# Eight-token score blocks by bands on VectorE in place of three score levels on TensorE

## The edit

Levels 0 to 2 no longer go through TensorE: their factors are not formed and there is no `consume` for them, but their running products (`SUF`, `PRE`) are still built, since levels 3 to 7 need them. In their place a block of eight tokens is handled as a diagonal and seven bands, one in each of the slots 0 to 7. Tokens are on partitions there. A band multiplies the carried queries with 1-f (`DT`), sums over the channels of each head, writes the four columns under a shifted unit matrix into `AD`, and, but for the last band, subtracts (q - q(1-f)) to carry the queries by the gate. GpSimd then moves the carried queries one partition down by a DMA of 127 partitions with 2 KB each, and the next band waits for it.

```diff
+L0 = 3
+NL = len(LEVELS) - L0
+BANDS = 2 ** L0
...
+        QD = at("QD", [P, 2, T], region_m)
+        QV = at("QV", [P, 2, T], region_m + 2 * T * 4)
...
 @block.gpsimd
...
+            for n in range(NP * (BANDS - 1)):
+                pool.wait_ge(band_ready, n + 1)
+                pool.dma_start(QV[0:P - 1, :, :], QD[1:P, :, :]).then_inc(band_moved, 16)
...
 def produce(n):
...
-                if m < P:
+                if L0 <= n and m < P:
                     q_right = ...
...
+                if n >= L0:
+                    dve.tensor_tensor(halves(KL[:, n % 2, :], m)[0], halves(K[:, :], m)[0], s_left,
+                                      ALU.mult).then_inc(level_ready, 1)
...
-            def diagonal(a):
-
-                dve.wait_ge(oml_loaded, 16)
-                row = OML[:, bass.ds(a * T, T)].unsqueeze(1).broadcast_to([P, 2, T])
-                dve.tensor_tensor(DT[:, :, :], DT[:, :, :], row, ALU.mult)
+            def band(a, j):
+
+                if j == 0:
+                    dve.wait_ge(oml_loaded, 16)
+                    row = OML[:, bass.ds(a * T, T)].unsqueeze(1).broadcast_to([P, 2, T])
+                    dve.tensor_tensor(DT[:, :, :], DT[:, :, :], row, ALU.mult)
+                    after()
+                else:
+                    dve.wait_ge(band_moved, 16 * ((BANDS - 1) * a + j))
+                q = GA[:, :, 0:T] if j == 0 else QV[:, :, :]
+                dve.tensor_tensor(QD[:, :, :], q, DT[:, :, :], ALU.mult)
                 after()
                 dve.tensor_reduce(ST[:, 20:24].rearrange("p (h b) -> p b h", b=2),
-                                  DT[:, :, :].rearrange("p b (h e) -> p b h e", h=2), AX.X, ALU.add)
-                after()
-
-            def diagonal_in():
-
-                eye = IDN[:, :].bitcast(U32).unsqueeze(1).broadcast_to([P, 4, P])
-                dve.copy_predicated(AD[:, :, :], eye, ST[:, 20:24].unsqueeze(2).broadcast_to([P, 4, P]))
+                                  QD[:, :, :].rearrange("p b (h e) -> p b h e", h=2), AX.X, ALU.add)
+                after()
+                if j < BANDS - 1:
+                    dve.tensor_tensor(QD[:, :, :], q, QD[:, :, :], ALU.subtract).then_inc(band_ready, 1)
+                eye = IDN[:, 0:P - j].bitcast(U32).unsqueeze(1).broadcast_to([P, 4, P - j])
+                dve.copy_predicated(AD[:, :, j:P], eye, ST[:, 20:24].unsqueeze(2).broadcast_to([P, 4, P - j]))
+                after()
...
 def attention(a, slot):                                   # VectorE
-                if slot == 1:
-                    diagonal(a)
-                    diagonal_in()
-                if 2 <= slot < 10:
+                if L0 + 2 <= slot < 10:
                     consume(a, slot - 2)
...
                 if slot < 8:
                     produce(slot)
+                if slot < BANDS:
+                    band(a, slot)
...
 def branch(...):                                          # VectorE, slot 14
                         dve.wait_ge(diag_gate, i + 1)
-                        dve.tensor_tensor(DT[:, :, :], DT[:, :, :], GA[:, :, 0:T], ALU.mult)
...
 def attention(a, c):                                      # TensorE
-                if (c % 2 == 0 and 4 <= c < 18) or c == 19:
+                if (c % 2 == 0 and 4 + 2 * L0 <= c < 18) or c == 19:
```

More of the change, by code:

```diff
@@ L196, in build @@
         XB = [b[:, 0:T] for b in (PS[1][:, 0, :], PS[1][:, 1, :], SC[0], SC[1], OB, SS)]
-        EPS_WRITTEN, IDN_WRITTEN, N_CONSTS = 1, 3, 35
+        EPS_WRITTEN, IDN_WRITTEN, N_CONSTS = 1, 3, 6 + 4 * (NL - 1) + 1
         raw_loaded = [sem(f"raw_loaded{i}") for i in range(RING)]
@@ L224, in build @@
         diag_gate = sem("diag_gate")
+        band_ready = sem("band_ready")
+        band_moved = sem("band_moved")
         x_turned = sem("x_turned")
@@ L497, in _ @@
             n_written = 6
-            for n, m in enumerate(LEVELS[:7]):
+            for n, m in enumerate(LEVELS[L0:7], L0):
                 for two in range(2):
@@ L507, in _ @@
                     n_written += 2
-            v = level_mask(7)
+            v = level_mask(7).rearrange("p (j r) -> p j r", r=BANDS)
             pool.affine_select(out=v, in_=v, compare_op=ALU.is_ge, fill=0.0, base=-1,
-                               pattern=[[1, P]], channel_multiplier=-1).then_inc(consts, 1)
+                               pattern=[[BANDS, P // BANDS], [0, BANDS]], channel_multiplier=-1).then_inc(consts, 1)
             pool.wait_ge(oml_copied, 1)
@@ L604, in branch @@
                         else:
-                            act.wait_ge(level_ready, 8 * a + 8)
+                            act.wait_ge(level_ready, NL * a + NL)
                         gates(i)
@@ L974, in produce @@
                 s_left, s_right = halves(SUF[:, :], m)
-                if m < P:
+                if L0 <= n and m < P:
                     q_right = QX[:, :, :].rearrange("p g (n two m) -> p g n two m", two=2, m=m)[:, :, :, 1, :]
-                if m < P:
                     for h in range(2):
                         side = KL[:, n % 2, (1 - h) * T:(2 - h) * T].rearrange("p (b n two m) -> p b n two m", b=2, two=2, m=m)[:, :, :, 1, :]
-                        op = dve.tensor_tensor(side, q_right[:, 2 * h:2 * h + 2],
-                                               p_right.rearrange("p (g n) m -> p g n m", g=4)[:, 2 * h:2 * h + 2], ALU.mult)
-                else:
+                        dve.tensor_tensor(side, q_right[:, 2 * h:2 * h + 2],
+                                          p_right.rearrange("p (g n) m -> p g n m", g=4)[:, 2 * h:2 * h + 2], ALU.mult)
+                elif m == P:
                     q_right = QX[:, :, :].rearrange("p (h two) x -> p h two x", two=2)[:, :, 1, :]
[L984 to L989, removed]
+                    dve.tensor_tensor(halves(KL[:, n % 2, :], m)[1], q_right, p_right, ALU.mult)
+                if n >= L0:
+                    dve.tensor_tensor(halves(KL[:, n % 2, :], m)[0], halves(K[:, :], m)[0], s_left,
+                                      ALU.mult).then_inc(level_ready, 1)
                 if m == T // 2:
@@ L1101, in branch @@
                     for c in (2 * slot, 2 * slot + 1):
-                        if a is not None and c == 2 * slot + 1 and 2 <= slot < 10:
-                            dve.wait_ge(level_done, 8 * a + slot - 1)
+                        if a is not None and c == 2 * slot + 1 and L0 + 2 <= slot < 10:
+                            dve.wait_ge(level_done, NL * a + (slot - L0 - 1))
                         if a is not None and c == 19:
@@ L1140, in branch @@
                             dve.tensor_copy(VEC0[0:KB, :], SS[0:KB, 0:P]).then_inc(oml_copied, 1)
+                            dve.memset(QV[:, :, :], 0.0)
                         dve.wait_ge(diag_gate, i + 1)
-                        dve.tensor_tensor(DT[:, :, :], DT[:, :, :], GA[:, :, 0:T], ALU.mult)
                     if slot == 15:
@@ L1520, in attention @@
             def attention(a, c):
-                if (c % 2 == 0 and 4 <= c < 18) or c == 19:
+                if (c % 2 == 0 and 4 + 2 * L0 <= c < 18) or c == 19:
                     n = 7 if c == 19 else (c - 4) // 2
-                    pe.wait_ge(level_ready, 8 * a + (n + 1))
-                    if n >= 2:
-                        pe.wait_ge(level_read, 8 * a + (n - 1))
+                    pe.wait_ge(level_ready, NL * a + (n - L0 + 1))
+                    if n >= L0 + 2:
+                        pe.wait_ge(level_read, NL * a + (n - L0 - 1))
                     if n == 7:
@@ L1538, in attention @@
                 if c == 19:
-                    pe.wait_ge(level_read, 8 * a + 7)
+                    pe.wait_ge(level_read, NL * a + (NL - 1))
                     turn(SC[0], [CS[:, b, :] for b in range(2)], scores_turned)
                 if c == 22:
-                    pe.wait_ge(level_read, 8 * a + 8)
+                    pe.wait_ge(level_read, NL * a + NL)
                     pe.wait_ge(scores_ready, a + 1)
```

## The program it belongs to

```python
u = rmsnorm(h, norm_w[layer])
proj = jnp.einsum('btd,dc->btc', u, w_in[layer])          # 256 x 4096 by 4096 x 24576, float32
...
f = lb + (1.0 - lb) * jax.nn.sigmoid(a_f)                 # gate of each token and key channel
log_f, k = jnp.log(f), 1.0 - f
# hgrn2_chunkwise, for each head, b = cumsum(log_f):
scores = jnp.einsum('bhtd,bhsd,bhtsd->bhts', qc, kc, jnp.exp(b_t - b_s))   # s <= t
o_intra = jnp.einsum('bhts,bhse->bhte', scores, vc)
...
z_a = jnp.einsum('btc,cd->btd', y_a, w_branch_a[layer])
```

## Where the time went without the edit

| what | value |
|---|---|
| time, median of 3 runs | 2803.79 us (2802.7 to 2804.0) |
| the profiled execution: its time, its span | 2802.33 us, 2800.6 us |
| TensorE (PE) busy | 2781.6 us, 99% of the span |
| VectorE (DVE) busy | 2209.1 us, 79% |
| ScalarE (ACT) busy | 1432.7 us, 51% |
| GpSimd (POOL) busy | 16.5 us, 1% |
| chain of waits that ended last | PE 98%, DVE 1% |
| `hi` (line 528), mean of one | 1060 ns |
| `lo` (line 850), mean of one | 1224 ns |

### One profiled run, no edit

One profiled execution on the slowest core, in us unless ns is written; L12 is line 12 of the kernel. 1 busy time (PEld: TensorE's weight loads), 2 busy tenths in 40 slices (PEclk: granted clock), 3 DMA queues, 4 the chain that ended last, 5 costly groups with the idle time before them and its releaser, 6 DMA issues.

```text
span 2800.6 us, 37150 instructions
## 1 busy us (share of the span) xinstructions
PE 2781.6 (99%) x12579; PEld 2308.7 (82%) x12579; DVE 2209.1 (79%) x2671; ACT 1432.7 (51%) x1670; POOL 16.5 (1%) x41
## 2 busy tenths in 40 slices
PE   8999999999999999999999999999999999999998
PEld 7888888888888888888888888888888888888886
DVE  6766766676678999999998778686878778886896
ACT  6443444444445656555555545454545445554554
POOL 2000000000000000000000000000000000000000
PEclk9999999999999999999999999999999999999999
DMA  7655555555556666666666666666666666666665
GB/s 241 206 178 174 185 180 177 175 182 183 177 178 195 202 201 199 210 203 199 201 201 217 201 215 213 199 217 192 216 212 211 204 209 217 233 215 221 226 214 199
DMA packets 417891, 565.56 MB, mean 202 GB/s; under 512 B 25857, under 2 KB 288642, under 8 KB 417666
## 3 DMA queue, kind: packets, MB, share of 16 engines
q1 hardware_dynamic: 417618, 563.25, 63.1%
q0 software_dynamic: 176, 1.06, 0.1%
HBM read 556.33 MB, written 7.87 MB: 201 GB/s over the span
## 4 chain that ended last, share of the span: by engine, by line
PE 98%; DVE 1%; DMA 0%; ACT 0%; DVEq 0%; issue 0%; SPq 0%; ACTq 0%
PE PS L1495 14%; PE PS L1497 14%; PE PS L1496 14%; PE QL L1628 13%; PE QL L1630 13%; PE QL L1629 13%; PE PS L1628 4%; PE PS L1630 4%; PE PS L1629 4%; PE QL L1535 1%; PE QL L1517 0%; DMA RP<-in_w_in 0%; DVEq L829 0%; PE PS L1517 0%; PE QL L1549 0%
## 5 line engine op out<-in xcount | busy, mean ns | idle before, releaser
L850 DVE TENSOR_TENSOR QS<-RP,QS 128x1024 fp32r<-128x1024 f32 x452 | 548.8, 1224 | 359.9 <-ACT QS L528 345.7
L528 ACT ACTIVATE QS<-RP 128x1024 fp32r<-128x1024 f32 x420 | 444.8, 1060 | 624.5 <-PE PS L1497 608.0
L1628 PE MATMUL QL<-QS,U 128*128 128x512 f32 x1566 | 610.1, 390 | 0.0
L1630 PE MATMUL QL<-QS,U 128*128 128x512 f32 x1566 | 609.3, 389 | 0.0
L1629 PE MATMUL QL<-QS,U 128*128 128x512 f32 x1566 | 609.2, 389 | 0.0
L1495 PE MATMUL PS<-QS,U 128*128 128x512 f32 x1276 | 505.1, 396 | 0.5 <-DVE QS L850 0.5
L1497 PE MATMUL PS<-QS,U 128*128 128x512 f32 x1276 | 497.1, 390 | 0.0
L1496 PE MATMUL PS<-QS,U 128*128 128x512 f32 x1276 | 496.9, 389 | 0.0
L644 ACT ACTIVATE QS<-QF 128x1024 fp32r<-128x1024 f32 (+1 forms) x266 | 263.2, 997 | 333.4 <-DVE QF L1173 203.8
L1630 PEld LDWEIGHTS QL<-QS,U 128*128 128x128 f32 x1566 | 293.9, 188 | 61.2
L1629 PEld LDWEIGHTS QL<-QS,U 128*128 128x128 f32 x1566 | 293.9, 188 | 60.7
(11 more groups left out here) (267 smaller groups left out, 3024.9 us busy)
## 6 DMA issues: line engine op xcount, KB each, us to landing
RP<-in_w_in SPq DMA_DIRECT2D x1024, 256.0 KB
RP<-in_w_in SPq DMA_DIRECT2D x256, 512.0 KB
RP<-in_w_out SPq DMA_DIRECT2D x128, 512.0 KB
RP<-in_w_branch_a SPq DMA_DIRECT2D x64, 512.0 KB
RP<-in_w_branch_b SPq DMA_DIRECT2D x64, 512.0 KB
XR<-in_x SPq DMA_DIRECT2D x16, 256.0 KB, 4.5
XS<-in_x SPq DMA_DIRECT2D x7, 512.0 KB, 6.0
merged_rows<-GA SPq DMA_DIRECT2D x7, 512.0 KB, 6.1
```

What stands on the lines that cost most here:

```text
L528: act.activation(WS[s][:, :, 0:OW], RAW[s][:, :, :], ACT.Copy).then_inc(hi_ready, 1)
L850: dve.tensor_tensor(WS[s][:, :, OW:2 * OW], RAW[s][:, :, :], WS[s][:, :, 0:OW], ALU.subtract).then_inc(lo_ready, 1)
L1628: pe.matmul(bank, top, w[:, 0:OW], start=start, stop=False)
L1630: return pe.matmul(bank, low, w[:, 0:OW], start=False, stop=stop)
```

## Timing with the edit

The edit cost 2.6% of the run time.

The changed kernel takes 2876.07 us (median of four, 2875.88 to 2876.92) beside 2803.24 us for the kernel before on the same chip: a ratio of 1.0262, 95% interval 1.025 to 1.0274, or 72.8 us more. Per pass of the branch stage that is 9.1 us.

What follows compares the result with a forecast made beforehand. TensorE was taken to bound the branch stage. VectorE's excess work and waits for moves were to cost 8 us a pass, 64 us for eight; with 10.6 us saved, +53 us gave 2857 us, between 2820 and 2905.

Steps and rivals of the forecast that it cites:

- What comes off TensorE: Branch stage: dropping four short matmuls a level, 0.44 us each level, saves 10.6 us over 3 levels in 8 passes.
- VectorE's work beyond the lead: Slots 0 to 7: VectorE needs 52.7 us in 43.6, 9 too much; about 6 us absorbed, 3 to 4 stall TensorE.
- The work: Slots 0 to 7: eight bands add 23 us to VectorE; less the old diagonal, consumes and factors, net some 18 us.
- The length: First part of a pass: VectorE's 34.5 + 18.2 = 52.7 us of work set against a stretch of 43.6 us.
- The stall: TensorE in each pass: 3 to 4 us of waiting from VectorE's extra work alone.
- The lead: Ring ahead of TensorE: three chunks of 2.93 us less a `hi`, a `lo` and handoffs, about 6 us.
- The moves: Between bands: VectorE waits half to one us for each of seven query shifts, 4 to 5 us a pass.
- The way to the other side: Branch stage: ring and quick landing absorb all excess, only 10.6 us saved, 2793 us; chance 0.08 for faster by over 0.2%.

## Review

### Why the prediction was right on the direction and wrong on two of its terms

The time came out slower, 2876 us, inside the forecast range of 2820 to 2905 and 19 us above the forecast 2857. The direction and the place were right; two terms of the sum were off, in opposite directions, so that the sum came so near was partly luck.

**Main cause.** VectorE runs its program in order, and the eight bands stand in the first eight slots of a pass, ahead of the `lo` that TensorE needs next. Those slots became VectorE-bound: in the pass read they last 57.8 us in place of 46.86, VectorE busy for 52.44 of them. With as many VectorE instructions of the same kinds spread over slots 0 to 10 (no moves, four of the bands writing to a free buffer) the kernel took 2793.3 us; with them crowded into slots 0 to 7, also without moves, 2870.4 us. The place alone is worth 77.1 us; the measured slowdown is 72.8 us.

**What comes off TensorE: right.** The forecast was 10.6 us for three levels in eight passes, from the 0.44 us between the start of a level's four matmuls and the start of what follows them. With the levels removed and only the diagonal left, the kernel took 2792.0 us beside 2802.6, that is 10.6 us less. The seven bands and their moves then cost 84.1 us, 10.5 us a pass.

**VectorE's work beyond the lead: the mechanism was right, the size wrong.** The forecast put 52.7 us of VectorE work into a stretch of 43.6 us, 9 us too much. It took off about 6 us of lead (how far VectorE may fall behind, thanks to the ring of four chunks, before TensorE has to wait) and left 3 to 4 us of stall a pass. That was too little: without the moves the bands cost 78.4 us, 9.8 us a pass.

- The work was fair. The stretch of 43.6 us was not the eight slots, which lasted 46.86 us before, with VectorE busy for 36.56. Busy for 52.44 us after, VectorE got 15.9 us more to do there; the forecast had 18.
- The length was not. A sum of busy times is no length: the gaps at VectorE's drains, with 0.86 us of waiting for ScalarE, made 57.8 us of 52.44. TensorE needs about 46.86 - 3 x 0.44 = 45.5 us for the same slots, so VectorE was 12.3 us too long, not 9.
- The stall. The lead was near the forecast: with four bands in place of eight, only 8.7 us were lost in the whole kernel. What it did not cover shows as two waits of TensorE, 7.6 us a pass in place of 3 to 4. One is for `lo`, 37.3 us in all. The other is 23.5 us in all: the transposes of the scores stand after chunk 19 in TensorE's order and wait for VectorE's last masked copy, although the next chunk is ready 1.7 us before they start.
- The clock, put at nothing in the forecast. Behind that second wait the granted clock falls to 1.2 GHz, which loses about 1.7 us a pass. With the transposes one chunk later the clock stayed at 1.00, and the kernel took 2851.9 us, 24.2 us less than the changed kernel; 13.1 us of that are shorter waits.
- The stop and restart of TensorE, also put at nothing. In the pass read, the longest `lo` wait cost 0.26 us more than its idle time; as an estimate from that, 35 such waits cost 9 us.

The two waits (37.3 and 23.5 us), the clock (8 x 1.7 = 13.6 us) and the restarts (9 us) sum to 83 us of the 84.1 us that the bands and their moves cost.

**The moves: wrong.** The forecast put 4 to 5 us a pass on waits for the queries' move, by a landing of 5.5 us taken from a load of 1 MB. The move carries 254 KB and landed 2.8 us after its issue. VectorE came back for it about 4.2 us after the end of the subtract (433.31 to 437.47 us), when it had been there for about 1 us:

```profile
432.62 0.69 DVE L1036 TENSOR_TENSOR QD<-QV,QD 128x512 f32<-128x512 f32 x1
...
433.63 0.53 POOL L524 DMA_DIRECT2D QV<-QD  x1 [5.62 <-DVE QD L1036]
...
437.47 0.69 DVE L1030 TENSOR_TENSOR QD<-QV,DT 128x512 f32<-128x512 f32 x1 [0.16 <-issue]
```

With moves and waits left out, only 5.7 us came back in the whole kernel, 0.7 us a pass. The sum was near because this overcount (some 30 us) offset part of the undercount in what VectorE's work costs (about 50 us).

The Trainium skill, "DMA: Bandwidth & Descriptors", section "Anatomy of one DMA — SWDGE (gpsimd) path", gives about 2.0 us plus the bytes at 436 GB/s for a move that GpSimd issues; as an estimate from that page, 2.6 us for 254 KB. The trace agrees, with 2.8 us.

**The way to the other side** was that the ring's lead and the quick landing of the move absorb everything, for 2793 us. With the bands crowded into eight slots it didn't happen; with them spread, and no moves, TensorE hardly waited (1.9 us for `lo` in all), and the time was 2793.3 us.

### What to carry to other kernels

An engine that feeds the bottleneck in program order is to be judged stretch by stretch, by the length of its instruction stream with the gaps at its drains, not by its busy share over the span: at 81% of the span VectorE held TensorE up in every pass, at 83% it held up almost nothing. Before adding work to such an engine, find the slots where it has room and compare the added work there with the lead of the buffers; below the lead the work is nearly free (three more bands cost 8.7 us), above it most of it shows (seven cost 84.1 us). When the feeder runs late, look for fixed places in the bottleneck's own order where it waits though other work is ready.

### What the runs showed of the hardware that was not expected

- One idle stretch of TensorE in each pass, 2.90 us in the pass shown and at most 3.3 us, was followed by a granted clock of 1.2 GHz, in all eight passes; the waits for `lo` ahead of it, at most 1.4 us each, were not followed by it in the pass shown. With the transposes one chunk later no wait for VectorE was longer than 1.6 us, and the mean granted clock of the span was 0.999 again (0.994 in the changed kernel).
- A one-partition shift of 254 KB inside SBUF (127 rows of 2 KB), issued by GpSimd while weights streamed at about 180 GB/s, landed in 2.8 to 3.0 us, 56 times out of 56.
